# Experts' outputs added to the residual rows in memory by the scatter, with gate weights applied inside the expert

### What is the reference?

```python
# one decoder layer on 512 prompt tokens and 8 sample tokens, D_MODEL = 1024; its second half:
def _moe(h, p):
    ...
    combine = jnp.einsum('tk,tke->te', wv, jax.nn.one_hot(eidx, N_EXPERTS, dtype=f32)).astype(t.dtype)
    out = jnp.zeros_like(t)
    for e in range(N_EXPERTS):              # 32 experts, two of them per token
        a = t @ p['w_gate'][e]              # 1024 x 512
        u = t @ p['w_up'][e]                # 1024 x 512
        out = out + combine[:, e:e + 1] * ((jax.nn.silu(a) * u) @ p['w_down'][e])
    return out.reshape(n, l, d)
...
    x = x + mix @ p['w_out']
    x = x + _moe(_rmsnorm(x, p['norm2_g']), p)
...
y_prompt = _rmsnorm(xp, final_norm_g)
```

### Which lines change?

`y2_d` gives way to `sum_d`, one row for each token, into which the residual rows are stored once, and the scatter adds to it (`compute_op=ALU.add`). Because two experts may add to the same row, each scatter waits until the one before has landed. The gate weight of each slot of each expert is now needed in the expert: VectorE forms a table of entries (`wentry`), TensorE turns it into weights by slot (`weights_table`, in the middle of the first expert's gate and up matmuls), and one operation multiplies silu, weight and up. The first operand copy, `xT_copy(0, 0)`, stands behind the making of the entries. The zero fill and `add_rows` are gone, and the end reads one row for each token, straight into `x2`. The loops over experts on SyncE, VectorE and GpSimd are written out; the ring has nine slots and the loads wait for the same releases.

```diff
-        y2_d = nc.dram_tensor("y2_d", (2 * NTOK, D), f32, kind="Internal").ap()
+        sum_d = nc.dram_tensor("sum_d", (NTOK, D), f32, kind="Internal").ap()
...
-        yin = ring[:, 0:3, :].rearrange("p s (c n) -> p (s c) n", n=D)
+        fsq = at_word(0, NT, D)
...
-        of_last = small(1016, 2, NT, 2)
-        cw3 = as_bf16(small(1040, NT * 2 * 2)).rearrange("p (t j w) -> p t j w", t=NT, j=2)
-        tok_cw = tiny[64:128, 92:94]
+        cwm = small(1016, NT, 2)
+        cw3 = as_bf16(small(1026, NT * 3)).rearrange("p (t j w) -> p t j w", t=NT, j=2)
+        cwt = small(1041, NE + NX + 1)[64:128]
+        cwx = small(1092, 1)[64:128]
+        wentry = as_bf16(view(18432, NT * (NE + NX + 1) * 3)).rearrange("p (k e w) -> p k e w", k=2 * NT, w=3)
+        tok_last = tiny[64:128, 92:93]
...
-            sp.wait_ge(zero_rdy, 1)
-            sp.dma_start(y2_d[0:1024, :].rearrange("(a p) n -> p a n", p=128), zeros.unsqueeze(1).to_broadcast([128, 8, D])).then_inc(zero_out, 16)
-            sp.dma_start(y2_d[1024:2 * NTOK, :], zeros[0:2 * NTOK - 1024]).then_inc(zero_out, 16)
...
+            def store_sum(n):
+
+                t = ORDER[n]
+                sp.wait_ge(o_ev, n + 1)
+                sp.dma_start(sum_d[t * 128:t * 128 + ROWS[t], :], x2[0:ROWS[t], t, :]).then_inc(x2_out, 16)
...
+            for n in range(NT - 1):
+                store_sum(n)
...
+            store_sum(NT - 1)
...
+            sp.wait_ge(dn_ps, NE - 1)
             for t in LAST_ORDER:
-                for c in range(2):
-                    r0 = c * NTOK + t * 128
-                    sp.dma_start(yin[0:ROWS[t], 2 * t + c, :], y2_d[r0:r0 + ROWS[t], :]).then_inc(y_in[t], 16)
+                sp.dma_start(x2[0:ROWS[t], t, :], sum_d[t * 128:t * 128 + ROWS[t], :]).then_inc(y_in[t], 16)
...
-                v, none, row, less = (ids[:, k, 0:n] for k in range(4))
+                v, none = (ids[:, k, 0:n] for k in range(2))
                 link(V.tensor_scalar(none, hi, 8.0, None, ALU.mult))
                 link(tt(v, none, lo, ALU.add))
                 link(V.tensor_scalar(none, v, 0.0, float(INVALID + 1), ALU.is_equal, ALU.mult))
-                link(V.scalar_tensor_tensor(row, v, -1.0, none, ALU.add, ALU.add))
-                link(V.tensor_scalar(less, row, float(NTOK), float(-NTOK), ALU.is_ge, ALU.mult))
-                tt(out[:, :, 0], less, row, ALU.add)
-                return V.tensor_copy(out[:, :, 1], row)
+                return V.scalar_tensor_tensor(out, v, -1.0, none, ALU.add, ALU.add)
...
+                    V.tensor_copy(cwx, cwt[:, bass.ds(x + NE, 1)]).then_inc(xx_cw, 1)
+                    dve.wait_ge(xx_cw, x + 1)
                     dve.wait_ge(xx_sg, x + 1)
-                    V.tensor_tensor(xhh[0:64], xsg[64:128], other[64:128, 1, :], ALU.mult).then_inc(xx_h, 1)
+                    V.scalar_tensor_tensor(xhh[0:64], xsg[64:128], cwx, other[64:128, 1, :], ALU.mult, ALU.mult).then_inc(xx_h, 1)
...
-                V.tensor_tensor(hh[0:64, u, :], sg[64:128, u, :], ps[64:128, 1, :], ALU.mult).then_inc(h_done, 1)
+                V.scalar_tensor_tensor(hh[0:64, u, :], sg[64:128, u, :], cwt[:, s:s + 1], ps[64:128, 1, :], ALU.mult, ALU.mult).then_inc(h_done, 1)
...
-            xT_copy(0, 0)
...
-            left, part = of_last[:, 0], of_last[:, 1]
-            link(tt(left, oh12[:, :, :, NE - 1], Wm, ALU.mult))
-            link(tt(left, left, cw.rearrange("p j t -> p t j"), ALU.mult))
+            cwj = cw.rearrange("p j t -> p t j")
+            link(V.tensor_copy(cwm, cwj))
             for k in range(3):
-                link(V.tensor_copy(cw3[:, :, :, k], left))
+                link(V.tensor_copy(cw3[:, :, :, k], cwm))
                 if k < 2:
-                    link(V.tensor_copy(part, cw3[:, :, :, k]))
-                    link(tt(left, left, part, ALU.subtract))
-            V.memset(cw3[:, :, :, 3], 0.0).then_inc(cw3_rdy, 1)
+                    link(tt(cwm, cwm, cw3[:, :, :, k], ALU.subtract))
+            cw3k = cw3.rearrange("p t j w -> p (t j) w").unsqueeze(2)
+            link(tt(wentry[:, :, NE:, :], xoh.unsqueeze(3).to_broadcast([128, 2 * NT, NX + 1, 3]),
+                    cw3k.to_broadcast([128, 2 * NT, NX + 1, 3]), ALU.mult))
+            link(tt(cw3, cw3, Wm.unsqueeze(3).to_broadcast([128, NT, 2, 3]), ALU.mult))
+            tt(wentry[:, :, 0:NE, :], oh12.rearrange("p t j e -> p (t j) e").unsqueeze(3).to_broadcast([128, 2 * NT, NE, 3]),
+               cw3k.to_broadcast([128, 2 * NT, NE, 3]), ALU.mult).then_inc(wentry_rdy, 1)
+            xT_copy(0, 0)
+            dve.wait_ge(cw_ps, 1)
+            V.tensor_reduce(cwt, psB[64:128, 3, 0:3 * (NE + NX + 1)].rearrange("c (e w) -> c e w", w=3), AX.X, ALU.add).then_inc(cwt_rdy, 1)
+            dve.wait_ge(cwt_rdy, 1)
             tile_step(0, 0, 0, before=False, own=True)
-            dve.wait_ge(zero_out, 32)
             dve.wait_ge(tokens_rdy, 1)
-            dve.wait_ge(cw_ps, 1)
-            V.tensor_copy(tok_cw[:, 0:1], tbl[:, NE - 1, 0:1])
-            link(V.tensor_reduce(tok_cw[:, 1:2], psB[0:C, 3, 0:3], AX.X, ALU.add))
-            V.tensor_scalar(picks, tokens, tok_cw[:, 0:1], tok_cw[:, 1:2], ALU.is_equal, ALU.mult).then_inc(picks_rdy, 1)
+            link(V.tensor_copy(tok_last, tbl[:, NE - 1:NE]))
+            V.tensor_scalar(picks, tokens, tok_last, None, ALU.is_equal).then_inc(picks_rdy, 1)
...
-            with dve.Fori(1, NE // 2 - 1) as i:
-                tile_step(i * 2 + 1, i, 1)
-                tile_step(i * 2 + 2, i, 0)
+            for s in range(3, NE - 1):
+                tile_step(s, (s - 1) // 2, s % 2)
...
-            def add_rows(t):
-                r = ROWS[t]
-                dve.wait_ge(y_in[t], 32)
-                for j in range(2):
-                    ins = V.scalar_tensor_tensor(x2[0:r, t, :], yin[0:r, 2 * t + j, :], cw[0:r, j, t:t + 1], x2[0:r, t, :],
-                                                 ALU.mult, ALU.add)
-                    if j == 0:
-                        link(ins)
-                ins.then_inc(f_acc, 1)
...
-                dve.wait_ge(f_acc, n + 1)
+                dve.wait_ge(y_in[t], 16)
...
-                return G.indirect_dma_start(out=y2_d[:, :], out_offset=bass.IndirectOffsetOnAxis(ap=rows_ap, axis=0),
-                                            in_=src, in_offset=None, bounds_check=2 * NTOK - 1, oob_is_err=False)
+                return G.indirect_dma_start(out=sum_d[:, :], out_offset=bass.IndirectOffsetOnAxis(ap=rows_ap, axis=0),
+                                            in_=src, in_offset=None, bounds_check=NTOK - 1, oob_is_err=False, compute_op=ALU.add)
...
-            def store(s, n_stored, u):
+            def store(s, n_stored, u, x_own):
+
                 stored(pool, n_stored, u)
-                G.tensor_copy(isc[:, u:u + 1], tbl[:, bass.ds(s, 1), 1]).then_inc(is_rdy, 1)
+                G.tensor_copy(isc[:, u:u + 1], tbl[:, bass.ds(s, 1)]).then_inc(is_rdy, 1)
+                with pool.If(x_own > 0):
+                    wait_before(xx_out, x_own * 16)
                 wait_before(y0_ev, s + 1)
                 pool.wait_ge(y1_ev, s + 1)
                 pool.wait_ge(is_rdy, s + 1)
+                stored(pool, n_stored + u, 1 - u)
                 scatter(yst[0:C, u, :], isc[:, u:u + 1]).then_inc(y_out[u], 16)
...
+                    stored(pool, n_stored, u)
+                    scatter(xyst[0:C, :], igx[:, 0:1]).then_inc(xx_out, 16)
...
-            pool.wait_ge(zero_out, 32)
+            pool.wait_ge(x2_out, 16 * NT)
             pool.wait_ge(xtbl_rdy, 1)
+            pool.wait_ge(wentry_rdy, 1)
...
+            def weights_table():
+                pe.wait_ge(wentry_rdy, 1)
+                for n, (t, j) in enumerate(itertools.product(range(NT), range(2))):
+                    r = ROWS[t]
+                    ins = mm(psB[64:128, 3, 0:3 * (NE + NX + 1)], row_oh[0:r, t, j, :], wentry[0:r, 2 * t + j].rearrange("p e w -> p (e w)"),
+                             n == 0, n == 2 * NT - 1)
+                ins.then_inc(cw_ps, 1)
...
+                def halfway():
+                    half_used(x0 >= x1)
+                    weights_table()
+
+                gate_up(ps[:, 1, :], xgT[:, u], s, halfway if split else None).then_inc(gu_ps, 1)
...
-            pe.wait_ge(cw3_rdy, 1)
-            for n, (t, j) in enumerate(itertools.product(range(NT), range(2))):
-                r = ROWS[t]
-                ins = mm(psB[0:C, 3, 0:4], row_oh[0:r, t, j, :], cw3[0:r, t, j, :], n == 0, n == 2 * NT - 1)
-            ins.then_inc(cw_ps, 1)
-            pe.wait_ge(picks_rdy, 1)
```

More of the change, by code:

```diff
@@ L170, in build @@
         pr = early(1008, 2, NE)
-        tbl = small(0, NE, 2)[0:C].bitcast(i32)
-        tblx = small(64, NX + 1, 2)[0:C].bitcast(i32)
+        tbl = small(0, NE)[0:C].bitcast(i32)
+        tblx = small(64, NX + 1)[0:C].bitcast(i32)
         ig = small(100, 2)[0:C].bitcast(i32)
@@ L207, in build @@
         xb = sb("xb", [1, NE + 1], i32)
-        zeros = at_word(46656, D)
```

(164 more changed lines are left out.)

### Where does the old version spend its time?

The page is one execution under the profiler, slowest core; times in us unless marked ns, Lnnn a source line. Parts: engine busy times, 40 slices in busy tenths (PEclk is TensorE's granted clock), DMA queues, the critical chain, the costliest instruction groups (busy, mean ns, idle before and its releaser), DMA issues.

```text
span 793.8 us, 9943 instructions
## 1 busy us (share of the span) xinstructions
PE 673.8 (85%) x3286; PEld 330.4 (42%) x3286; DVE 274.9 (35%) x560; ACT 160.2 (20%) x313; POOL 90.2 (11%) x161
## 2 busy tenths in 40 slices
PE   6999989999988889998899877878777777787882
PEld 3488878954547333343233322322222222222220
DVE  7798993365465311211011211111111111111158
ACT  3587310422421010111011100110001100101113
POOL 4100000000001111122012121111111111111000
PEclk9999999999996999999899999998999999989995
DMA  9422025396127799999999999999999999999262
GB/s 335 167 106 107 1 103 227 108 370 272 56 95 286 262 373 365 406 403 383 427 410 407 404 420 407 418 404 413 414 390 409 421 416 410 379 415 411 86 229 107
DMA packets 28470, 242.55 MB, mean 306 GB/s; under 512 B 6450, under 2 KB 6962, under 8 KB 15488
## 3 DMA queue, kind: packets, MB, share of 16 engines
q1 hardware_dynamic: 21600, 229.69, 71.9%
q0 software_dynamic: 5360, 8.46, 3.2%
q10 hardware_dynamic: 1456, 3.62, 1.2%
HBM read 233.52 MB, written 17.33 MB: 316 GB/s over the span
## 4 chain that ended last, share of the span: by engine, by line
PE 49%; DMA 31%; DVE 11%; issue 4%; ACT 3%; SPq 1%; POOLq 0%; DVEq 0%; ACTq 0%; POOL 0%
DMA mem<-in_w_gu 28%; PE psA L1284 26%; PE psB L1284 22%; DVE mem L661 5%; DMA mem<-y_d 1%; DMA mem<-hn_d,mem 1%; DVE mem L1106 1%; ACT mem L616 1%; DVE mem L800 1%; ACT front_c L603 1%; DVE mem L812 1%; DMA mem<-in_w_vb 1%; PE psA L1289 0%; DVE mem L842 0%; DVE mem L843 0%
## 5 line engine op out<-in xcount | busy, mean ns | idle before, releaser
L1284 PE MATMUL psA<-mem 128*64 128x512 f32 (+8 forms) x1380 | 323.3, 526 | 47.8 <-DMA mem<-in_w_gu 31.8
L1284 PE MATMUL psB<-mem 128*64 128x512 f32 (+6 forms) x1242 | 282.5, 553 | 42.9 <-DMA mem<-in_w_gu 26.6
L1284 PEld LDWEIGHTS psA<-mem 128*64 128x64 f32 (+4 forms) x1380 | 153.2, 156 | 198.4 <-issue 158.7
L1284 PEld LDWEIGHTS psB<-mem 128*64 128x64 f32 (+2 forms) x1242 | 118.5, 157 | 188.6 <-issue 158.9
L661 DVE TENSOR_TENSOR mem<-mem 128x512 f32<-128x512 f32 (+20 forms) x116 | 64.7, 570 | 24.2 <-ACT mem L520 20.1
L1200 POOL DMA_INDIRECT y_d<-front_c,mem x31 | 28.3, 913 | 319.0 <-DVE front_c L1036 319.0
L1052 DVE TENSOR_TENSOR front_c<-front_c,psA 64x512 f32<-64x512 f32 x16 | 11.0, 690 | 150.3 <-ACT front_c L603 150.3
L1052 DVE TENSOR_TENSOR front_c<-front_c,psB 64x512 f32<-64x512 f32 x15 | 10.3, 690 | 146.9 <-ACT front_c L603 146.9
L1195 POOL DMA_INDIRECT mem<-hn_d,mem x34 | 33.4, 981 | 100.3 <-DVE mem L996 70.8
L603 ACT ACTIVATE front_c<-psA 64x512 f32<-64x512 f32 x16 | 9.4, 589 | 153.6 <-PE psA L1284 153.6
L603 ACT ACTIVATE front_c<-psB 64x512 f32<-64x512 f32 x15 | 8.8, 589 | 141.4 <-PE psB L1284 141.4
(11 more groups left out here) (222 smaller groups left out, 378.4 us busy)
## 6 DMA issues: line engine op xcount, KB each, us to landing
mem<-in_w_gu SPq DMA_DIRECT2D x64, 2048.0 KB, 32.8
mem<-in_w_down SPq DMA_DIRECT2D x32, 2048.0 KB, 28.5
mem<-in_w_out SPq DMA_DIRECT2D x2, 2048.0 KB, 8.1
y_d<-mem SPq DMA_DIRECT2D x1, 4096.0 KB, 11.8
mem<-y_d SPq DMA_DIRECT2D x8, 512.0 KB, 7.6
mem<-in_x_T SPq DMA_DIRECT2D x8, 260.0 KB, 8.5
mem<-in_w_vb SPq DMA_DIRECT2D x8, 256.0 KB, 8.7
mem<-in_x_prompt SPq DMA_DIRECT2D x4, 512.0 KB, 11.1
```

The costliest lines, as they stand in the source:

```text
L1284: return nc.tensor.matmul(out, lhsT, rhs, start=start, stop=stop, skip_group_check=True)
```

### How fast was the old version?

| | before |
|---|---|
| median of 3 runs | 800.49 us (797.19 to 803.76) |
| profiled execution, its own time | 795.51 us |
| its span in the trace | 793.8 us |
| granted TensorE clock, mean | 0.952 |
| TensorE busy | 673.8 us (85%) |
| VectorE busy | 274.9 us (35%) |
| weight and other hardware-issued DMA (q1) | 229.69 MB, 71.9% of 16 engines |
| gathers and scatters, software-issued DMA (q0) | 8.46 MB, 3.2% of 16 engines |
| memory read, written | 233.52 MB, 17.33 MB |

### Faster or slower?

New time over old: 1.0067, so slower.

The changed kernel took 804.98 us (median of 12 runs, 801.72 to 808.41), the kernel before beside it 799.53 us: a ratio of 1.0067, 95% interval 1.0045 to 1.0088. That is 5.4 us slower, a small loss but outside the uncertainty.

The account below looks back on a forecast made before the run. The prediction took the expert stage to be bound by the weight stream. From 800.5 us it took off 7.5 for the end and added 1 for the start and 6 for the scatters: 800 us, range 788 to 814.

Parts of the forecast that it names:

- the stream term: Expert stage: each scatter becomes read-add-write; 11 us added if the read costs as much as the write, 6 us taken.
- The row that it read: Profile of 440 to 760 us: weights took 89.6% of the sixteen DMA engines, software-issued gathers and scatters 4.8%.
- case of a read that hides altogether: Expert stage: if the extra read of the adding scatter hides, the kernel takes 793 us.
- what bounds the kernel: Expert stage: the weight stream uses nearly all DMA engine time, so traffic added there moves the end.
- the end: After the last expert: half the reads and no weighting, so additions follow TensorE; about 7.5 us saved.
- The slower last scatter: Ahead of the final reads: it has room, as reads were issued at 757.14 us and there are fewer.
- The start: Before the first expert: computing all weights makes the operand copy about 1.5 us late; net 0 to 1 us lost.

### Why was the prediction wrong: the adding scatter costs about twice a plain one, and next to nothing of it hides?

**Outcome.** The change made the kernel slower by 5.4 us (804.98 us against 799.53 us, ratio 1.0067, 95% interval 1.0045 to 1.0088), where no change was forecast (800 us, with a range of 788 to 814 us).

**Main cause.** The scatter that adds to rows in memory takes about twice the DMA engine time of one that writes them, and in the expert stage that time is taken from the weight stream. With the add as the one edit to the kernel before, the time rose from 799.37 us to 811.01 us (11.6 us; ratio 1.0151, interval 1.0086 to 1.0216), and the share of software-issued DMA went from 3.2% to 4.5% of the engines, 11.0 us. With the add alone taken out of the changed kernel, the time fell from 804.98 us to 794.68 us, below the kernel before. The shorter end won back about half.

**The step that failed: the size of the stream term.** The prediction priced the extra read of an adding scatter at 11 us if it costs as much as the write, and then took 6 us, for a read that in part overlaps; it gave no reading for that overlap. Next to nothing was seen to hide: the software-issued queue rose by 11.5 us in the changed kernel, and the share of the queue that carries the weights fell from 95.2% to 93.5% between 300 and 720 us. With 11 us in place of 6 the prediction's own sum gives 805 us, close to the 804.98 us measured; part of that closeness is luck, as its other terms are not known to the microsecond. The row that it read, from 440 to 760 us, adds up to 94.4% and runs past the last wait for weights, which ended at 722.5 us. From 300 to 720 us the two queues of the kernel before add up to 100.1%, so no engine stood idle to take up added time. Its case of a read that hides altogether is also off by its own terms: 800.5 - 7.5 + 1 is 794 us, not 793. The Trainium skill, page "DMA: Bandwidth & Descriptors", section "Rules for kernel authors", says that an accumulate reads its destination and writes it later. The time agrees with a second pass over the row (1.4 percentage points of the engines more), while the recorded bytes (8.46 MB in both) do not show that read.

**Right: what bounds the kernel.** The prediction said that the weight stream fills the engines, so that added DMA traffic moves the end. Issuing every plain scatter of the kernel before a second time into an unread tensor, 4.19 MB more, cost 13.8 us (813.20 us, ratio 1.0163, interval 1.0101 to 1.0224). Between 300 and 720 us the software-issued queue rose from 4.9% to 7.0%, and the one with the weights fell from 95.2% to 93.3%, much as with the add. That run also issues each scatter twice on GpSimd and waits for both; what these add was not separated.

**Right: the end, with its size less sure.** About 7.5 us were expected from fewer reads and no weighting. In the trace the first addition of the last expert's rows starts 2.02 us after TensorE begins them, where it was 9.74 us, so 7.7 us less. Put alone into the kernel before, this end brought 799.37 us to 793.66 us (ratio 0.9911, interval 0.9879 to 0.9944): 5.7 us by the medians, 4.5 to 9.7 us by the interval. The slower last scatter did have room: the reads behind it were issued at 777.01 us, 7.3 us before TensorE began the last rows at 784.34 us.

**The start: the size came out, by another way.** The prediction had the first operand copy late by about 1.5 us because VectorE first works out the weights of all experts, and a net loss of 0 to 1 us. The copy came 1.34 us later and the second expert's matmuls 0.48 us later, but not for that reason: VectorE was done with the new work and idle for 1.30 us when TensorE's transposes let the copy start. The first gather of rows had been issued 1.15 us later (251.17 against 250.02 us), when a store to the gathered rows had landed. With the same new work and a plain scatter the gather was issued at 250.04 us, and the copy came only 0.39 us later than before. So the 1.34 us are luck; why that store landed later stays open.

**Refuted as main cause: the waits between scatters.** Each scatter of the changed kernel waits for the one before. The changed kernel with a plain scatter keeps all these waits and took 794.68 us, ratio 0.9936 (0.9909 to 0.9963). In the changed kernel's trace a scatter took 9.3 us to land in the median, from 300 to 720 us, and experts followed each other about every 16 us (the scatters of three experts in a row were issued at 648.06, 663.61 and 680.90 us).

**What was not settled.** The add alone and the short end alone add up to 5.9 us lost, beside the 5.4 us of the whole change. What is left for waits, start and written-out loops together is within the uncertainty, and which of them has what part was not tried.

### What carries over to other kernels?

An add in the scatter is not free work moved off a compute engine: here it cost about as much DMA time as a second scatter of the same rows, and a stream that already filled the engines paid for nearly all of it. Before moving work into a DMA, add up the queue shares in the stretch where it will run; where they reach 100%, put the full price into the sum, and compare it with what the work costs at present. Here VectorE work and reads at the very end, worth 5.7 us when taken out alone, were traded for 11.6 us spread over the expert stage.

### What did the runs show of the hardware?

The records of an adding scatter give the same packets and bytes as those of a plain one (5360 packets, 8.46 MB of the queue), and the memory-read total does not rise either (233.52 MB with and without the add in the kernel before). These memory totals do not follow what a scatter moved: with every scatter issued twice, memory written rose by 8.66 MB (17.33 to 25.99 MB), which is 33 scatters of 64 rows of 4 KB, while the packets carried 4.19 MB more. Only the time of the packets tells of the add: the queue took 3.2% of sixteen engines without it and 4.5% with it. Issuing it on GpSimd also took longer, 1.43 us against 0.90 us, seen in two timelines at the last expert scatter:

```profile
762.55 0.90 POOL L1185 DMA_INDIRECT sum_d<-front_c,mem  x1 [4.10 <-DVE front_c L1030]
```
```profile
768.21 1.43 POOL L1200 DMA_INDIRECT y_d<-front_c,mem  x1 [5.87 <-DVE front_c L1036]
```

The first is the changed kernel with a plain scatter, the second the kernel before with an adding one. GpSimd was idle until VectorE released it ahead of both (4.10 and 5.87 us), so it had the time.
